# Reordering a u product, a weight load and the pooling weights' folding in a one-layer hybrid decoder step

### What is the reference?

```python
def decoder_layer(x, ...):
    h = rmsnorm(x, g_mix)
    u, v, p, q, gate_logits = split(h @ w_in)
    # A: chunked spatial gating, chunks of 128 positions, 4 groups
    vhat = layernorm(gelu(v), g_v, b_v)
    a = gelu(u) * (tril(w_s[g]) @ vhat + b_s[g]) @ w_out_a
    # B: causal pooling over windows of 2, 4, 8, 16 positions
    b = groupwise(mean_of_window(p) - p, w_pool) * pool_scale @ w_out_b
    # C: attention of q to 256 memory tokens, 4 heads
    k, v = split(rmsnorm(mem, g_mem) @ w_kv)      # sample group: cached
    c = softmax(q @ k.T / 8) @ v @ w_out_c
    g_a, g_b, g_c = split(sigmoid(gate_logits))
    x = x + (g_a * a + g_b * b + g_c * c) @ w_o
    x = x + square(relu(rmsnorm(x, g_ffn) @ w_up)) @ w_down
    return x          # and, at the end of the network, a final rmsnorm
```

### Which lines change?

Three moves, none of which adds or removes arithmetic. TensorE's list takes `U(2, 2)` and the second pair of value products `AV(0, 1)` ahead of `MIX(2, 0)`; VectorE's list takes `AV(0, 1)` ahead of `MIX(2, 0)`, and ScalarE's list stays as it is. GpSimd asks for the key/value weights after the inverse roots of `VF(4, 4)` instead of ahead of `MIX(0, 0)`. `WPO(m + 1)` stands inside merge chunk `m`, before the branch products of its fourth split, instead of at the head of its own chunk, on TensorE and VectorE.

```diff
--- before.py
+++ after.py
@@ -661,9 +661,9 @@
             S(0, 1)
             U(2, 1)
             AV(0, 0)
+            U(2, 2)
+            AV(0, 1)
             MIX(2, 0)
-            AV(0, 1)
-            U(2, 2)
             MIX(2, 1)
             U(2, 3)
             MIX(2, 2)
@@ -756,10 +756,12 @@
             B(0, 4)
             B(1, 4)
             B(2, 4)
+            WPO(3)
             for m in range(3, 8):
-                WPO(m)
                 for si in range(5):
                     G(m, si)
+                    if si == 3 and m < 7:
+                        WPO(m + 1)
                     B(m, si)
 
             for t in range(NT):
@@ -1585,13 +1589,13 @@
             rstd(6)
             rstd(7)
             mask(0)
-            load("kv")
             MIX(0, 0)
             MIX(0, 1)
             rstd(8, 2)
             MIX(0, 2)
             MIX(0, 3)
             VF(4, 4)
+            load("kv")
             rstd(10, 2)
             for g in range(4):
                 MIX(1, g)
```

### Where does the old version spend its time?

One profiled execution on the slowest core, in us unless ns is written; L12 is line 12 of the kernel. 1 busy time (PEld: TensorE's weight loads), 2 busy tenths in 40 slices (PEclk: granted clock), 3 DMA queues, 4 the chain that ended last, 5 costly groups with the idle time before them and its releaser, 6 DMA issues.

```text
span 923.9 us, 15092 instructions; the slowest of 8 cores (922.9 to 924.1 us)
## 1 busy us (share of the span) xinstructions
PE 905.3 (98%) x5169; PEld 462.5 (50%) x5169; DVE 386.6 (42%) x643; ACT 309.0 (33%) x541; POOL 262.9 (28%) x285
## 2 busy tenths in 40 slices
PE   8999899999999999999999999999999999999996
PEld 3556464445555555544555444554445544455443
DVE  4686572332422222349432443224431244321576
ACT  4447947854222222224333001330013300133333
POOL 3253316242433344424343001230013300133112
PEclk9999999999999999999999999999999999999998
DMA  9983687041961222197720505005041050310133
GB/s 189 249 237 71 118 143 138 1 68 25 232 106 28 46 48 42 45 241 117 121 41 1 92 1 86 6 1 92 1 73 20 1 92 1 59 34 1 69 160 159
DMA packets 37942, 75.15 MB, mean 81 GB/s; under 512 B 23134, under 2 KB 24157, under 8 KB 34414
## 3 DMA queue, kind: packets, MB, share of 16 engines
q0 software_dynamic: 6480, 37.75, 25.4%
q1 hardware_dynamic: 31100, 36.15, 14.1%
q10 hardware_dynamic: 290, 0.30, 0.1%
HBM read 94.49 MB, written 10.22 MB: 113 GB/s over the span
## 4 chain that ended last, share of the span: by engine, by line
PE 94%; ACT 2%; DMA 1%; issue 1%; DVE 1%; POOLq 0%; POOL 0%; ACTq 0%; DVEq 0%
PE bank L276 93%; DMA slot<-wpk 1%; ACT L777 1%; PE bank L295 1%; ACT X L777 0%; DMA X<-x 0%; ACT CR L777 0%; DVE X L1057 0%; ACT fA L777 0%; DVE X L1049 0%; POOLq L79 0%; DVE wpbd L1053 0%; POOL stats L1478 0%; DVE hT L1057 0%; DVE fA L1057 0%
## 5 line engine op out<-in xcount | busy, mean ns | idle before, releaser
L276 PE MATMUL bank<-hT,slot 128*128 128x436 bf16 (+3 forms) x2480 | 466.6, 347 | 1.6 <-ACT X L777 1.0
L276 PEld LDWEIGHTS bank<-hT,slot 128*128 128x128 bf16 x2480 | 239.0, 98 | 214.0 <-issue 4.5
L276 PE MATMUL bank<-slot,CR 128*128 128x512 bf16 (+1 forms) x1384 | 296.3, 377 | 0.0
L777 ACT ACTIVATE fA<-bank 128x436 f32<-128x436 f32 (+2 forms) x208 | 111.3, 543 | 321.7 <-PE bank L276 307.8
L276 PEld LDWEIGHTS bank<-slot,CR 128*128 128x128 bf16 x1384 | 135.4, 98 | 159.7
L1057 DVE SCALAR_TENSOR_TENSOR X<-bank,stats,X 128x512 f32<-128x512 f32 (+1 forms) x137 | 102.3, 747 | 118.4 <-PE bank L276 118.4
L777 ACT ACTIVATE fW<-bank 128x436 f32<-128x436 f32 (+2 forms) x103 | 54.8, 534 | 165.8 <-PE bank L276 157.3
L1478 POOL TENSOR_TENSOR CR<-fA 128x436 bf16<-128x436 f32 (+1 forms) x69 | 67.5, 980 | 106.8 <-ACT fA L777 104.1
L1049 DVE TENSOR_TENSOR CR<-fA 128x436 bf16<-128x436 f32 (+1 forms) x51 | 32.8, 646 | 115.8 <-ACT fA L777 115.8
L1049 DVE TENSOR_TENSOR fA<-bank,fA 128x436 f32<-128x436 f32 (+1 forms) x77 | 42.8, 604 | 83.3 <-PE bank L276 83.2
L777 ACT ACTIVATE CC<-X 128x1024 bf16<-128x1024 f32 (+2 forms) x36 | 36.3, 1009 | 81.3 <-DVE X L1049 42.0
(11 more groups left out here) (111 smaller groups left out, 474.2 us busy)
## 6 DMA issues: line engine op xcount, KB each, us to landing
slot<-wpk POOLq DMA_DIRECT2D x27, 1024.0 KB, 12.3
X<-x SPq DMA_DIRECT2D x30, 512.0 KB, 8.4
y<-hT SPq DMA_DIRECT2D x16, 512.0 KB, 2.6
slot<-wpk POOLq DMA_DIRECT2D x6, 512.0 KB, 13.1
X<-x POOLq DMA_DIRECT2D x4, 512.0 KB, 19.8
CR<-ck POOLq DMA_DIRECT2D x4, 512.0 KB, 10.2
CR<-cv POOLq DMA_DIRECT2D x4, 512.0 KB, 12.8
CR<-mem SPq DMA_DIRECT2D x2, 512.0 KB, 6.3
```

What stands on the lines that cost most here:

```text
L276: return pe.matmul(out, lhsT=lhsT, rhs=rhs, start=first, stop=last)
L777: return act.activation(out=out, in_=in_, func=func, **kw)
```

### How fast was the old version?

| what | before |
|---|---|
| median of 3 runs (lowest to highest) | 926.5 us (925.57 to 928.93) |
| the profiled execution, its own time | 925.71 us |
| span of that execution, slowest core | 924.1 us |
| TensorE busy (page of the profile) | 905.3 us, 98% |
| VectorE, ScalarE, GpSimd busy | 42%, 33%, 28% |
| all waits of TensorE listed with an engine or DMA as releaser | 9.1 us |
| last piece of unbroken matmuls in the chain that ended last | 231.77 us on, 685.26 us long |
| key/value weights: issue by GpSimd; first product that reads them | 45.75 us; 82.86 us |
| a 1 MB weight load, issue to landing (median) | 12.3 us |

### What did the forecast say?

The prediction took TensorE to bound the kernel, busy for 905.3 of 924.1 us. Its terms, the lost lead, ScalarE's shifted work and the falling clock, summed to plus 0.5 to 1.5 us; it forecast 927.2 us, range 924.0 to 930.0.

### Faster or slower?

Run time stayed within half a per cent, up by 0.50%.

| what | before | after |
|---|---|---|
| median of 20 runs | 925.82 us | 930.58 us |
| ratio after / before, 95% interval | | 1.0050 (1.0041 to 1.0059) |
| profiled execution, its own time | 925.71 us | 927.75 us |
| span of the slowest core in it | 924.1 us | 926.1 us |
| fastest and slowest core in it | 922.9, 924.1 us | 923.4, 926.1 us |

The kernel became 4.8 us slower. The profiled execution after was the fastest of its 20 runs, so its profile shows less than half of the loss.

The account below looks back on a forecast made before the run.

Parts of the forecast that it names:

- The lead of TensorE: From about 96 us, TensorE gets about 3 us ahead by the reordering and was expected to lose that at once.
- two banks of the ring: MIX(2, 2) needs AV(0, 0)'s bank, emptied at 103.3 us; P(12) needs U(2, 2)'s, emptied at 105.6, so starts 0.7 us later.
- A clock that falls behind the new waits: TensorE's clock falls again over the new idle times ahead of MIX(2, 2) and P(12), adding up to 1 us.
- 1.7 us of it to be regained in the old rows: Around U(2, 2) at 96 us, some 1.7 us of half clock on TensorE may go with the new order.
- The key/value load costs nothing: Load moved from 45.75 to about 62 us lands near 75, 8 us before its product at 82.86; no TensorE wait hung on it.
- The folding of the pooling weights: It lies in a stretch of 685 us without a wait of TensorE, so it was to change nothing.
- The strongest way to the other side: ScalarE's part doesn't hold TensorE back, the lead of 3 us stays, and the time is 923.5 us; no chance given.

### Why was the prediction wrong?

It forecast 927.2 us, within 924.0 to 930.0, no change over half a per cent being likeliest; 930.58 was measured. The loss has two causes. The later key/value load let other transfers run ahead, which delayed TensorE's own program: 2.8 us with the load moved alone. The reordering gave `P(12)` a bank that is emptied late: 1.8 us with the new order alone, by the medians.

*The lead of TensorE would be lost at once: right.* It said that ScalarE's unchanged list would hold TensorE back at two banks of the ring, and that `P(12)` would begin about 0.7 us later, as its bank is now the one of `U(2, 2)`. The waits came, 1.54 and 1.82 us long, and counted from the first value product `P(12)` began 0.90 us later on core 2 (11.01 us behind it instead of 10.11). With the clock full, the stretch from the first value product of `S(0)` to that of `S(1)` took 20.13 us instead of 19.25: 0.88 us, where the prediction had some 0.5 for ScalarE's shifted work. With `P(12)` given another bank and the new order kept, it took 19.22 or 19.23 us on all cores, so that bank is the cause.

*A clock that falls behind the new waits adds up to 1 us: mis-sized.* It added 0.8 to 2.0 us, on six of eight cores of the profiled execution. With idle matmuls in both waits the clock stayed full and the stretch was 20.20 to 20.29 us on every core. Half clock cost nothing before, since it lay ahead of waits for ScalarE that TensorE would have had anyway (19.24 to 19.29 us with it, 19.24 to 19.25 without); after, it lies behind them. The prediction saw 1.7 us of it to be regained in the old rows and didn't ask whether that was on the path. The new order alone brought the median span of the cores from 923.7 to 925.6 us.

*The key/value load costs nothing, as it lands 8 us ahead of its product: the step that failed.* The load itself was in time. But moved alone it made the kernel 0.32% slower (0.21 to 0.44%), 929.57 against 926.76 us. With it out of the way the last of the row tiles landed sooner, and the batch of loads that SyncE asks for behind that tile went out at 49.4 to 51.2 us instead of 54.6 to 58.7. On core 2, data kept the DMA engines 93 to 95% busy from 55 to 64 us, when TensorE's next 16 KB of program was due. Over five kernels with the load at its new place that packet started after 59 us, and as late as 62.6, on 26 of 40 cores, against 2 of 16 with the load at the old one, and TensorE stood for up to 4.1 us in the middle of eight transposes, on some cores with half clock behind it. With the load moved alone, the three cores on which TensorE did not stand so had spans of 922.6 to 923.7 us, as before, and the five on which it did 924.3 to 927.3 us. Holding the batch back to its old time moved the packet to 58.2 us at the latest and closed every hole near 61 us, which shows the mechanism; the time stayed at 931.21 us, since row tiles, batch and load then collided and TensorE waited 1.46 to 2.96 us for mem's second tile.

In the changed kernel itself only the fastest of 20 runs was traced, and TensorE stood there 1.61 us at most. That its slower runs hold the longer holes is inferred from the other kernels with the load moved.

The Trainium skill, Runtime: NRT & Kernel Launch, section "Instruction fetch mechanics", says that program is refilled in 16 KiB blocks by a DMA queue of the sequencer's own, and that crossing a block is "mostly hidden". The trace agrees with the size (0.72 MB in 44 packets) and differs on the cost, up to 4.1 us here.

*The folding of the pooling weights: nothing, not tried alone.* The load moved alone (929.57 us) loses what load and folding together do (929.30 us), so little is left for it. And the part of the run that holds all of the folding, from the first value product of `S(1)` to the end, is 810.0 to 810.4 us long on the cores before and 809.9 to 810.4 after.

*One core was summed, and the metric is the slowest of eight.* Both losses differ by core and run. With the new order alone 928.78 us was measured, with the load moved alone 929.57, against 926.98 and 926.76 before in the same sessions: 1.8 and 2.8 us, together 4.6, against 4.8 for the change. That they simply add up is not shown: the first one's ratio, 0.9976 to 1.0026, includes no loss at all, and the slowest of eight cores need not bear both losses. The strongest way to the other side, 923.5 us, did not come about, as ScalarE held TensorE back.

### What carries over to other kernels?

When a transfer moves, follow the queue behind it: what starts sooner because it is gone, and what that meets, program fetch included; a hole marked "issue" inside a run of like matmuls, with an instruction packet late among full DMA engines, is its sign. Where banks are handed out in a ring by program order, a reordered product changes the bank, and so the reader, of a product eight takes later; count both rings before a move. And ask of a fallen clock whether the work under it was on the path at all before counting it as something to regain.

### What did the runs show of the hardware?

I had not expected that program fetch could stop TensorE in a kernel without branches: nine of 40 cores stood over 2 us, with the DMA engines at least 89% busy ahead of the packet. Nor that waits of 0.67 and 1.24 us in one place (before), or 1.54 and 1.82 us (after), bring half clock on some cores and not on others of the same execution: four of eight, and six of eight. The idle matmuls, which multiply by zeros, were enough to keep the clock full on all eight.
